# Two lanes of a chunked delta rule: the second lane placed eight stages behind the first

## The chip, the cores and the metric

The kernel runs on one core of one Trainium2 chip. The metric is the device time of one execution in microseconds (us). The engines are named as the profile names them: PE is TensorE (matrix products), PEld its weight loads, DVE is VectorE, ACT is ScalarE, POOL is GpSimd, SP is SyncE (it issues most transfers). L839 means line 839 of the kernel.

## The reference, cut to what matters

The program is a model of two parts on 512 tokens of width 1024: two layers of a first block (feed-forward, a mixer of Fourier, dilated and differential attention, feed-forward), and then one layer of a second block. Only a piece of the second block is touched: the gated delta rule, which runs over the sequence in both directions and adds the two results:

```
def _gated_delta_chunked(q, k, v, g, beta):
    ...
    tmat = lower + jnp.eye(c, dtype=jnp.float32)
    rhs = jnp.concatenate([v * beta[..., None], kb * jnp.exp(g)[..., None]], axis=-1)
    sol = lax.linalg.triangular_solve(tmat, rhs, left_side=True, lower=True, unit_diagonal=True)
    u, w = sol[..., :dv], sol[..., dv:]
    ...
    def step(state, inp):
        qg_i, kg_i, u_i, w_i, qk_i, gl_i = inp
        v_new = u_i - jnp.einsum('bhck,bhkv->bhcv', w_i, state)
        o_i = jnp.einsum('bhck,bhkv->bhcv', qg_i, state) + jnp.einsum('bhij,bhjv->bhiv', qk_i, v_new)
        state = state * gl_i[..., None, None] + jnp.einsum('bhck,bhcv->bhkv', kg_i, v_new)
        return state, o_i
...
    o_fwd = _gated_delta_chunked(q, k, v, g[0], beta[0])
    o_bwd = flip(_gated_delta_chunked(flip(q), flip(k), flip(v), flip(g[1]), flip(beta[1])))
    o = (o_fwd + o_bwd).transpose(0, 2, 1, 3)
```

There are four heads of 128 channels. The two directions share nothing but their inputs and the sum at the end.

## The kernel before, in words

The whole kernel is written as one instruction stream for each engine, and the streams are tied together by semaphores. Each engine takes its instructions in the order of its stream: an instruction whose wait is not met holds up everything behind it on that engine. Most of the program is a long row of weight jobs, each a product of a weight tile of 128 columns with the activations in three passes (L436 to L438); SP loads the weights (L388), ACT makes their high parts (L946, L948) and POOL their low parts (L401).

The delta rule works on chunks of 128 tokens, so a direction has four chunk steps, one after the other, because each needs the state that the one before left. Each direction is a **lane**: lane 0 goes forward (chunk = step), lane 1 backward (chunk = 3 - step). A chunk step is cut into 17 stages, each a block of products on PE for the four heads and what DVE or ACT makes of them:

- stage 0: PE spreads the decay row and the beta row over the partitions (L828, L829) and forms keys by keys (L832) and keys by queries (L834). DVE takes differences (L2033 to L2036), ACT takes three exponentials of them (L1337 to L1339), and DVE multiplies four times (L2041, L2042, L2043, L2045). The first of the four waits for ACT and for L834.
- stage 1: PE transposes (L839), DVE masks and subtracts (L2048, L2049).
- stages 2 to 13: six levels of a triangular inverse by doubling. An even stage is a product (L846), which DVE masks (L2054), and a transpose (L849), which ACT copies (L1342); the odd stage after it is a product of the two (L855), which DVE subtracts (L2056). At the last level the product is L857, and DVE first makes two scaled operands (L2058, L2059) and then subtracts (L2060).
- stage 14 (SOLVE): two products (L862, L864), which ACT copies (L1347, L1348).
- stage 15 (STATE): a product with the state, not in step 0 (L870); DVE subtracts (L2067) and scales the keys (L2068).
- stage 16 (OUTPUT): outputs and state update (L874 to L879); DVE updates the state head by head (L2073; in step 0 a copy, L2076) and adds up the output (L2078).

Each lane has buffers and PSUM banks of its own (LANE, L333; banks 2 to 4 and 5 to 7, and bank 0 or 1 for beta), and semaphores of its own. What the lanes share are the engines. The order of the work on PE, ACT and DVE comes from one generator, lane_stages (L350), which all three streams run through: L799 on PE, L1332 on ACT, L1960 on DVE. Before the change it yields the same stage of both lanes in turn, lane 0 first:

```
            for i in range(4 * STAGES):
                for d in range(2):
                    yield d, i // STAGES, i % STAGES
```

Three other pieces of work hang on the stages of lane 1. Its steps 1 and 2 carry four parts that prepare the memory input of a later cross attention (memory_part, L357): at stages 0 and 8 a transfer of 256 KB issued from ACT's queue (L1367), then short operations on ACT (L1371, L1375) and DVE (L1997, L2004 to L2007). Step 3 of lane 1 carries four Silu operations on ACT (L1344) and, at stages 4 and 8, the squares of two finished outputs on DVE (L1957, L1958). They stay at the same stages of lane 1.

SP and POOL have nothing to do with the lanes. The weights that the next jobs want are loaded and split before the lanes end; after both lanes PE goes on with a sum (L450) and a first job (L436), DVE with the squares of the other two outputs, a norm and L1977, and the following jobs wait for the evacuation at L2012.

Of the kernel before, what the change touches and what calls it, by code (L numbers as in the profile page):

```python
# [213 lines left out]
def build(nc, jobs, x_in, small_in, mem_in, pos_in, rel_in, lam_in, dft_in, hot_in, eye_in, sel_in,  # L214
          window_in, chunk_in, swap_in, rows8_in, out):
    NJ = jobs.shape[0]
    with ExitStack() as ctx:
# [121 lines left out]
        beta_rows = T[0:8, 7]  # L339
        g_rows = pt[0:8, AB]  # L340
        STAGES = 17
        SOLVE, STATE, OUTPUT = 14, 15, 16
        X_DONE = 3 * KT

# [5 lines left out]
        def lane_stages():  # L350


            for i in range(4 * STAGES):
                for d in range(2):
                    yield d, i // STAGES, i % STAGES

        def memory_part(d, s, stage):  # L357

# [57 lines left out]
        def _(pe):  # L416
# [352 lines left out]
            def delta_net():  # L769
# [29 lines left out]
                for d, step, stage in lane_stages():  # L799
                    lane_pe(d, step, stage)  # L800
# [134 lines left out]
        def _(act):  # L935
# [375 lines left out]
            def delta_net():  # L1311
# [20 lines left out]
                for d, s, stage in lane_stages():  # L1332
                    memory_act(d, s, stage)
                    if stage == 0:
                        b0 = ps[2 + 3 * d]
                        act.wait_ge(chunk_terms[d], c.next(f"terms{d}"))
                        act.activation(LANE[d][5], b0[:, :], ACT.Exp)  # L1337
                        act.activation(stats[:, 224 + 8 * d:232 + 8 * d], stats[:, 224 + 8 * d:232 + 8 * d], ACT.Exp)
                        act.activation(LANE[d][4], LANE[d][4], ACT.Exp).then_inc(chunk_act[d], c.up(f"ca{d}"))  # L1339
                    elif stage < SOLVE and stage > 1 and stage % 2 == 0:  # L1340
                        act.wait_ge(turned[d], c.next(f"turned{d}"))
                        act.activation(LANE[d][3], ps[4 + 3 * d][:, :], ACT.Copy).then_inc(turn_copied[d], c.up(f"turn_copied{d}"))  # L1342
                        if (d, s) == (1, 3) and stage < 10:
                            act.activation(pt[:, DG + stage // 2 - 1], pt[:, DG + stage // 2 - 1], ACT.Silu)  # L1344
                    elif stage == SOLVE:
                        act.wait_ge(chunk_mm[d], c.next(f"mm{d}", 16))
                        act.activation(LANE[d][2], ps[2 + 3 * d][:, :], ACT.Copy)  # L1347
                        act.activation(LANE[d][3], ps[3 + 3 * d][:, :], ACT.Copy).then_inc(chunk_act[d], c.up(f"ca{d}"))  # L1348
                        c.up(f"mm{d}", 2 if s else 1)
# [77 lines left out]
        def _(dve):  # L1427
# [485 lines left out]
            def delta_net():  # L1913
# [46 lines left out]
                for d, chunk_step, stage in lane_stages():  # L1960
                    lane_dve(d, chunk_step, stage)
                    memory_dve(d, chunk_step, stage)
                    if (d, chunk_step) == (1, 3) and stage in (4, 8):
                        output_squares(stage // 4)
# [228 lines left out]
```

## Time and profile before

| | |
|---|---|
| time of the kernel before, median of 3 | 3734.37 us (3733.26 to 3742.38) |
| the profiled execution | 3740.04 us, of which the span of its instructions is 3738.3 us |
| mean granted TensorE clock | 0.967 |
| busy in the span | PE 94%, PEld 77%, DVE 43%, ACT 37%, POOL 40% |
| chain of work that ended last | PE 88%, DVE 7%, ACT 2%, issue 2% |

The page gives such shares for the whole program, in which the weight jobs are most of PE's time. What the lanes do has to be read from the timeline of their own stretch. A timeline row has the start in us from the start of the span, the duration, the engine, the line, what is written and read, and how many instructions are merged; where an engine stood idle before a row, the idle time and what released it stand in brackets.

### The profile page before, as it was taken

Reading aid. Unit: us, or ns where it says so; the run is one execution under the profiler, and the core shown is the slowest. Engines: PE = TensorE matmul, PEld = TensorE weight load, DVE = VectorE, ACT = ScalarE, POOL = GpSimd, SP = SyncE. Lnnn points to the kernel's source line nnn. Section 1 sums busy time; section 2 is a strip of 40 time slices with the busy share of each in tenths; the row PEclk is TensorE's granted clock in tenths of the full one; section 3 lists DMA queues with packets and bytes.
Section 4 is the critical chain, followed back from the end, with each engine's and each line's share of the span. In section 5 each row is a group of like instructions: output and inputs, shape, how many; then the busy total and the mean of one; then the engine's idle time right before and its main releaser. Section 6 shows DMA issues by size and latency. Waiting matters only on the chain.

```text
span 3738.3 us, 50030 instructions
## 1 busy us (share of the span) xinstructions
PE 3511.4 (94%) x16516; PEld 2872.7 (77%) x16516; DVE 1597.6 (43%) x2302; ACT 1380.8 (37%) x2387; POOL 1481.7 (40%) x1124
## 2 busy tenths in 40 slices
PE   8999998999999999999989999998897987889997
PEld 6888885778888888878757888886677886558886
DVE  4223525644322432244275442324786665243224
ACT  4223323644322432242346342324463233233222
POOL 4445431354444554454213544444220024224443
PEclk9999998999999999999989999999998998989998
DMA  3223321222222222232112322222120012113222
GB/s 113 98 98 101 116 73 38 69 96 95 96 97 100 97 101 99 97 122 95 57 44 73 107 94 97 96 95 90 51 74 9 10 40 90 45 51 100 97 95 90
DMA packets 87302, 309.08 MB, mean 83 GB/s; under 512 B 9823, under 2 KB 11873, under 8 KB 87060
## 3 DMA queue, kind: packets, MB, share of 16 engines
q1 hardware_dynamic: 82512, 297.96, 23.8%
q10 hardware_dynamic: 4676, 9.62, 0.9%
q8 instruction: 70, 1.15, 0.1%
q14 instruction: 44, 0.36, 0.0%
HBM read 305.36 MB, written 2.17 MB: 82 GB/s over the span
## 4 chain that ended last, share of the span: by engine, by line
PE 88%; DVE 7%; ACT 2%; issue 2%; ACTq 0%; DMA 0%; POOL 0%; DVEq 0%; POOLq 0%; SPq 0%
PE ps L436 26%; PE ps L438 25%; PE ps L437 25%; PE ps L846 1%; PE ps L586 1%; PE ps L855 1%; PE ps L609 1%; PE ps L849 1%; PE ps L916 1%; PE ps L599 1%; PE ps L524 0%; PE ps L755 0%; PE ps L901 0%; DVE x L1733 0%; PE ps L734 0%
## 5 line engine op out<-in xcount | busy, mean ns | idle before, releaser
L401 POOL TENSOR_TENSOR w_lo<-raw,w_hi 128x512 fp32r<-128x512 f32 x1120 | 1481.5, 1328 | 2227.5 <-ACT w_hi L946 1754.3
L436 PE MATMUL ps<-u_hi,w_hi 128*128 128x512 f32 (+1 forms) x2990 | 1177.1, 394 | 36.2 <-DVE u_lo L1722 16.4
L437 PE MATMUL ps<-u_hi,w_lo 128*128 128x512 f32 (+1 forms) x2990 | 1158.0, 387 | 0.0
L438 PE MATMUL ps<-u_lo,w_hi 128*128 128x512 f32 (+1 forms) x2990 | 1157.7, 387 | 0.0
L436 PEld LDWEIGHTS ps<-u_hi,w_hi 128*128 128x128 f32 x2990 | 568.1, 190 | 165.1 <-issue 36.2
L437 PEld LDWEIGHTS ps<-u_hi,w_lo 128*128 128x128 f32 x2990 | 568.0, 190 | 115.4 <-issue 5.8
L438 PEld LDWEIGHTS ps<-u_lo,w_hi 128*128 128x128 f32 x2990 | 567.3, 190 | 114.4
L948 ACT ACTIVATE w_hi<-raw 128x512 fp32r<-128x512 f32 x560 | 352.4, 629 | 764.9 <-PE ps L438 764.3
L436 PE MATMUL ps<-m_hi,w_hi 128*128 128x512 f32 x1344 | 529.5, 394 | 14.9 <-DVE m_lo L1467 11.9
L946 ACT ACTIVATE w_hi<-raw 128x512 fp32r<-128x512 f32 x560 | 350.9, 627 | 514.6 <-PE ps L438 475.3
L437 PE MATMUL ps<-m_hi,w_lo 128*128 128x512 f32 x1344 | 524.9, 391 | 0.0
L438 PE MATMUL ps<-m_lo,w_hi 128*128 128x512 f32 x1344 | 524.8, 390 | 0.0
L1463 DVE TENSOR_TENSOR T<-ps,rs 128x512 f32<-128x512 f32 x284 | 196.2, 691 | 752.8 <-PE ps L438 750.2
L436 PEld LDWEIGHTS ps<-m_hi,w_hi 128*128 128x128 f32 x1344 | 253.7, 189 | 71.1 <-DVE m_lo L1467 9.8
L438 PEld LDWEIGHTS ps<-m_lo,w_hi 128*128 128x128 f32 x1344 | 253.4, 189 | 53.2
L437 PEld LDWEIGHTS ps<-m_hi,w_lo 128*128 128x128 f32 x1344 | 253.8, 189 | 52.2 <-issue 0.2
L1479 DVE SCALAR_TENSOR_TENSOR x<-ps,x 128x512 f32 x112 | 77.5, 692 | 342.6 <-PE ps L438 342.6
L1474 DVE TENSOR_TENSOR T<-T 128x512 f32<-128x512 f32 x110 | 181.6, 1651 | 18.7 <-DVE T L1463 16.0
L971 ACT ACTIVATE m_hi<-T 128x512 f32 (+1 forms) x130 | 82.1, 632 | 277.5 <-DVE T L1474 217.0
L1467 DVE TENSOR_TENSOR m_lo<-T,m_hi 128x512 f32 (+1 forms) x138 | 97.7, 708 | 128.7 <-ACT m_hi L971 116.2
L1463 DVE TENSOR_TENSOR pt<-ps,rs 128x512 f32<-128x512 f32 (+1 forms) x76 | 52.4, 690 | 223.5 <-PE ps L438 223.0
L966 ACT ACTIVATE T<-T 128x512 f32<-128x512 f32 x110 | 69.8, 634 | 20.4 <-DVE T L1463 10.6
(410 smaller groups left out, 2772.7 us busy)
## 6 DMA issues: line engine op xcount, KB each, us to landing
raw<-jobs SPq DMA_DIRECT2D x560, 512.0 KB, 3.3
tab<-vec_dram ACTq DMA_DIRECT2D x8, 448.0 KB, 5.1
x<-x_in SPq DMA_DIRECT2D x4, 512.0 KB, 7.2
out<-x SPq DMA_DIRECT2D x8, 256.0 KB, 2.0
tab<-dft_in ACTq DMA_DIRECT2D x2, 901.0 KB, 4.7
tab<-chunk_in ACTq DMA_DIRECT2D x1, 1024.0 KB, 4.9
tab<-mem_in ACTq DMA_DIRECT2D x4, 256.0 KB, 3.0
tab<-vec_dram ACTq DMA_DIRECT2D x4, 128.0 KB, 7.2
```

What stands on the lines that cost most here:

```text
L401: pool.tensor_tensor(w_lo[:, s, w], raw[:, s, w], w_hi[:, s, w].bitcast(F32), ALU.subtract).then_inc(lo_done[s], 1)
L436: pe.matmul(ps[bank][:, 0:n], w_hi[:, s, w], hi[:, k, 0:n], start=k == ks[0], stop=False)
L437: pe.matmul(ps[bank][:, 0:n], w_lo[:, s, w], hi[:, k, 0:n], start=False, stop=False)
L438: last = pe.matmul(ps[bank][:, 0:n], w_hi[:, s, w], lo[:, k, 0:n], start=False, stop=k == ks[-1])
L946: act.activation(w_hi[:, s, half_of(0)], raw[:, s, half_of(0)], ACT.Copy).then_inc(hi_done[s], 1)
L948: act.activation(w_hi[:, s, half_of(1)], raw[:, s, half_of(1)], ACT.Copy).then_inc(hi_done[s], 1)
L966: act.activation(dst, src, func, bias=bias).then_inc(silu_done, c.up("silu"))
L971: act.activation(tile(m_hi, k), hf if src is None else src, ACT.Copy).then_inc(m_hi_done, c.up("m_hi"))
L1463: dve.tensor_tensor(dst, ps[s][:, :], rs[:, :], ALU.mult).then_inc(evac[s], c.up(f"evac{s}"))
L1467: dve.tensor_tensor(tile(m_lo, k), hf if src is None else src, tile(m_hi, k).bitcast(F32), ALU.subtract).then_inc(m_ready, c.up("m"))
L1474: dve.tensor_tensor(hf, sg, ur, ALU.mult).then_inc(h_done, c.up("h"))
L1479: dve.scalar_tensor_tensor(out=tile(x, k), in0=ps[s][:, :], scalar=scale, in1=tile(x, k), op0=ALU.mult, op1=ALU.add).then_inc(evac[s], c.u ...
```

## The change

BEHIND is 8. In round i the generator yields stage i of lane 0 and stage i - 8 of lane 1, as far as these exist; there are 76 rounds in place of 68. Lane 0 is alone for the first eight rounds and lane 1 for the last eight. In between stage 8 of lane 0 goes with stage 0 of lane 1, stage 16 with stage 8, and stage 0 of the next chunk step with stage 9.

```diff
         STAGES = 17
+        BEHIND = 8
...
-            for i in range(4 * STAGES):
+            for i in range(4 * STAGES + BEHIND):
                 for d in range(2):
-                    yield d, i // STAGES, i % STAGES
+                    at = i - d * BEHIND
+                    if 0 <= at < 4 * STAGES:
+                        yield d, at // STAGES, at % STAGES
```

## Rows read from the trace of the kernel before

**Rows 1.** Table by stretch of the lanes: start:end, length, busy us of each engine, clock

```profile
core 0: us, PE busy (x) PEld busy (x) DVE busy (x) ACT busy (x) POOL busy (x), PEclk, DMA share, GB/s
2820.67:3045.09 224.42, 201.27 (x1600) 193.45 (x1601) 143.58 (x271) 57.65 (x108) 2.48 (x2) 0.94 0.03 8
```

**Rows 2.** Timeline of step 0, one level of the inverse, lane 0 (T) and lane 1 (pt)

```profile
2843.41 0.97 PEld L846 LDWEIGHTS ps<-T 128*128 128x128 f32 x8
2844.30 0.47 PEld L849 LDWEIGHTS ps<-eye,T 128*128 128x128 f32 x4
2845.05 0.60 ACT L1342 ACTIVATE T<-ps 128x512 f32<-128x512 f32 x1 [2.67 <-PE ps L849]
...
2846.07 0.97 PEld L855 LDWEIGHTS ps<-T 128*128 128x128 f32 x8
...
2847.27 0.69 DVE L2056 TENSOR_TENSOR T<-T,ps 128x512 f32<-128x512 f32 x1 [0.64 <-PE ps L855]
2848.01 0.97 PEld L846 LDWEIGHTS ps<-T 128*128 128x128 f32 x8
```

**Rows 3.** Timeline of step 1's end: stages 13 to 16, lane 0 (T) and lane 1 (pt)

```profile
2916.73 0.97 PEld L857 LDWEIGHTS ps<-T 128*128 128x128 f32 x8
...
2917.93 0.69 DVE L2058 TENSOR_TENSOR T<-pt,stats 128x512 f32<-128x512 f32 x1 [0.64 <-PE ps L857]
...
2919.88 0.97 PEld L862 LDWEIGHTS ps<-T 128*128 128x128 f32 x8 [1.16 <-DVE T L2060]
...
2921.68 0.97 PEld L862 LDWEIGHTS ps<-pt 128*128 128x128 f32 x8
...
2924.91 0.97 PEld L870 LDWEIGHTS ps<-pt 128*128 128x128 f32 x8 [0.47 <-ACT pt L1348]
...
2926.11 0.30 PEld L876 LDWEIGHTS ps<-T 128*128 128x128 f32 x2 [0.23 <-DVE T L2068]
...
2929.09 1.12 DVE L2073 SCALAR_TENSOR_TENSOR T<-T,stats,ps 128x128 f32<-128x128 f32 x4 [1.70 <-PE ps L879]
...
2930.13 0.68 DVE L2078 COPY pt<-ps 128x512 f32<-128x512 f32 x1
```

**Rows 4.** Timeline of step 2's start: stages 0 and 1, and the first product of stage 2

```profile
2931.66 0.29 PEld L828 LDWEIGHTS ps<-pt 8*128 8x128 f32 x2
...
2933.75 0.16 DVE L2033 TENSOR_TENSOR stats<-ps,stats 128x4 f32<-128x4 f32 x1 [0.25 <-PE ps L829]
...
2935.62 0.29 PEld L828 LDWEIGHTS ps<-pt 8*128 8x128 f32 x2
...
2936.36 0.69 DVE L2041 TENSOR_TENSOR T<-ps,T 128x512 f32<-128x512 f32 x1 [1.35 <-ACT T L1339]
...
2943.91 0.71 PEld L839 LDWEIGHTS ps<-eye,pt 128*128 128x128 f32 x4 [4.06 <-DVE pt L2045]
...
2945.24 1.78 PEld L846 LDWEIGHTS ps<-T 128*128 128x128 f32 x8 [0.62 <-DVE T L2049]
```

**Rows 5.** Timeline, marks of the run: stages 0, 2 and 8 of step 0, stages 8 and 16 of step 3

```profile
2829.70 0.68 DVE L2045 TENSOR_TENSOR T<-T,ps 128x512 f32<-128x512 f32 x1
...
2836.77 1.78 PEld L846 LDWEIGHTS ps<-T 128*128 128x128 f32 x8 [0.61 <-DVE T L2049]
...
2852.61 0.97 PEld L846 LDWEIGHTS ps<-T 128*128 128x128 f32 x8
...
3017.79 0.97 PEld L846 LDWEIGHTS ps<-T 128*128 128x128 f32 x8
...
3042.41 0.30 PEld L876 LDWEIGHTS ps<-pt 128*128 128x128 f32 x2
```

**Rows 6.** Timeline of step 3: squares of an output on DVE, in lane 1's stage 4

```profile
3011.01 0.68 DVE L1957 TENSOR_TENSOR T<-pt 128x512 f32<-128x512 f32 x1
...
3011.73 0.69 DVE L1958 TENSOR_REDUCE stats<-T 128x4 f32<-128x512 f32 x1
```

**Rows 7.** Timeline of PE in the later cross attention: four transposes after equal pauses

```profile
3225.32 0.66 PE L910 MATMUL ps<-eye,T 128*128 128x128 f32 x4 [2.61 <-DVE T L2093]
...
3251.29 1.12 PE L910 MATMUL ps<-eye,T 128*128 128x128 f32 x4 [2.61 <-DVE T L2093]
```

## The prediction, made before the change was run

> **What bounds the kernel now.** I read the page first: PE is busy 94% of the span and carries 88% of the chain that ended last. That is the weight jobs, which the change leaves alone. So I went to the table by stretch for the lanes alone: 224.42 us, 6.0% of the span, PE busy 201.27 of them [rows 1]. The 23 us in which PE stands still there are the most that any new order could win, and the question is who fills them. That is read from the timeline, stage by stage.
>
> In a level of the inverse one lane's turn is 4.60 us [rows 2]: from lane 0's L846 at 2843.41 to its next one at 2848.01. PE's own work in it, for both lanes, is twice (0.89 for L846, 0.44 for L849, 0.89 for L855), 4.44 us. So **with both lanes at the same stage PE already has 0.16 us of pause in twelve of the seventeen stages**. The pauses stand at stages 13 to 16 and at stages 0 and 1: 1.16, 0.47 and 0.23 us [rows 3], 4.06 and 0.62 us [rows 4], 6.5 us in a chunk step. After the pause of 4.06 us L846 takes 1.78 us in place of 0.97 [rows 4]: PE came back at the lower of its two clock levels, 1.2 in place of 2.4 GHz.
>
> **Delays read from the rows.** A reader of a block of four products starts 1.20 us after the block's start (L855 to L2056, [rows 2]); of four transposes 0.75 (L849 to L1342). PE follows a single DVE instruction 0.74 us after that one's start (L2056 to L846); three in a row take 1.95 (L2058 to L862, [rows 3]), which makes one every 0.60. PE follows an ACT copy of 0.60 at about 0.65, an estimate with a hand-over of 0.05, as no row of the levels waits for ACT alone.
> - Lone lane, one level: L855 0.89 + 0.75 + 0.65 = 2.29 after L846, the next L846 1.20 + 0.74 = 1.94 later: 4.23 us. **A lane alone takes 4.23 us for what both lanes together do in 4.60.**
> - L857 to L862: 1.20 + 1.95 = 3.15. L862 to L870: 3.23, directly from lane 1's rows [rows 3]. L870 to L876: 1.20 + 0.61 + 0.74 = 2.55. L876 to the next step's L828: 2.98 to L2073, 1.04 to L2078, 0.74 to PE: 4.76.
> - L828 to L839: 2.09 to L2033, 2.61 to L2041, three more instructions at 0.60, 0.74: 7.24 [rows 4]. PE's work of stage 0 is 3.96 of these (L828 of lane 0 to L828 of lane 1). L839 to L846: 0.75 + 0.61 + 0.75 = 2.11.
>
> **The change, part by part.** It adds and removes no instruction; it moves the same blocks, and there are three stretches.
>
> *The body*, both lanes at work. A lane in the middle of the inverse takes 4.60 us a level beside another one half a level off, too: its chain of 1.94 + 1.33 + 1.33 is 4.60. Now one lane passes stages 13 to 1 while the other is in its levels, and each round hands PE one of the other's blocks (0.89, or 1.33 with the transposes) to fill a wait. Walking PE's queue, PE waits
> - before L862: 3.15, filled by 0.89 + 0.89: 1.37;
> - before L870: 3.23, filled by 1.78 + 1.33: 0.12;
> - before L876: 2.55, filled by 0.89 + 0.89: 0.77;
> - before the next L828: 4.76, filled by 2.67 + 1.33: 0.76;
> - before L839: 7.24, filled by 3.96 + 0.89: 2.39. Nothing more can come, since the other lane's next L846 needs its L2056, and that stands on DVE behind all of stage 0, whose fourth multiplication ends at 7.10;
> - then 0.16 and 0.18 for that L2056 and for L2049.
>
> That is 5.75 us a lane and 11.5 a chunk step, against 6.5 before: **side by side, one lane's stage 0 hid most of the other's; a stage of the inverse is too short to do that.** With 23.06 us of PE work a lane, 11.5 of pauses and about 0.3 in the levels a chunk step is 57.9 us. From lane 0's stage 8 in step 0 to the same in step 3 are three such steps, less 2.15 for each lane's step 0 (it has no L870 and less of L876) and 0.76 that lane 1's first L828 needn't wait: 168.8 us. Before it was 3017.79 - 2852.61 = 165.2 [rows 5]. Body: +3.6.
>
> *The lead-in*, lane 0 alone. L839 can go at 2829.70 + 0.74, L846 2.11 later, and three lone levels of 4.23 later lane 0 is in stage 8: at 2845.2 in place of 2852.61 [rows 5]. Lead-in: -7.4.
>
> *The run-out.* From lane 0's stage 8 of the last step: 2.09 to lane 1's L828, 7.24 to its L839, 8.04 to lane 0's L857 (7.54 of PE work for both lanes, 0.5 of waits), 3.15 + 3.23 + 2.55 to its L876, 2.67 to lane 1's stage 8: 29.0. From there lane 1 is alone. Its L855 of stage 9 comes 2.70 later (DVE is at lane 0's state first), its next blocks after 2.04 (stage 10), 2.29, 1.94 and 2.29 (L857), then 3.15, 3.23 and 2.55 to its L876: 20.2, and 49.2 in all. The squares on DVE, 1.4 us each [rows 6], cost a pause before; the first now delays lane 0's L2058 by 0.7, the second 0.1: 50.0. Before it was 3042.41 - 3017.79 = 24.6 [rows 5]. Run-out: +25.4. What follows lane 1's last L876 (its state, the two last squares, the norm, L1977) is unchanged and waits for lane 1, so all of it arrives late.
>
> Sum: -7.4 + 3.6 + 25.4 = +21.6 us.
>
> *The clock.* Before, each step had a slow start; the first level of step 0 took 6.64 us (2836.77 to 2843.41, [rows 2, 5]) in place of 4.60, 2.0 more, and the body's 165.2 holds three such. The lead-in keeps one: PE has 0.44 us of work in the 4.7 us before its L846: +2.0. For the seven later pauses of 2.39 us the nearest rows are pauses of 2.61 us, after which four transposes took 0.66 us once and 1.12 another time [rows 7]: bounds 0 and 7 x 2.0 = 14, and I take 3, near the lower end, as the pause is shorter. In the run-out PE has work for half of the time, in pauses of at most 2.3 us; lower bound 0, upper bound the lower clock throughout, 0.9 us for each block of 0.89 on the lone path, 10 us; I take 0, since its levels have pauses of 1.05 us, far from rows 7.
>
> *Edits at nothing.* The four transfers of lane 1's memory parts go out from ACT's queue at the same stages of lane 1, two stages ahead of their readers, 3.0 us to land by the page; a stage 0 beside them covers that, or 4.6 us of a level. Without that cover ACT would stand, and with it the copies of both lanes, by some 3 us. Their DVE operations fall behind lane 1's own and cost 0.1 us at most in the walk. Silu's table load comes after the last exponential, as before. SP's and POOL's queues hold nothing of the lanes. A gain from lane 0's early end can't come: PE's next job stands behind lane 1 in its stream.
>
> So I forecast +26.6 us. The profiled execution took 3740.04 us, 1.7 more than its span, and would take 3766.6; the median is 5.7 us below the profiled execution, and I put the forecast on it: **3761 us**.
>
> **Rivals.**
> 1. *Not slower: the other lane covers every wait.* If DVE's stage 0 didn't stop the other lane, PE would run through the body: three times 47 us, less 3.6 for the blocks that step 0 lacks, 27.7 us under the old 165.2. Lead-in -5.4; the run-out, without 6 us of pauses, +19.4. Sum -13.7, 3721 us. For it speaks that PE is busy only 90% of the lanes' time; against it, that L2056 stands behind L2045 in DVE's one stream. It decides at a wait before L839 of under 1 us.
> 2. *The clock falls in every pause and in the lone stretch.* +21.6 + 2 + 14 + 10: 3782 us. For it speaks one of rows 7, against it the other. The Trainium skill says on its page "TensorE: Matmul & The Clock Gate", section "A second HAM failure mode: psum-queue depth-cycling", that short idle times between groups of matmuls can come often enough to let the clock swing between its levels; by that rule this rival would hold, and the levels of rows 2, with only 0.16 us of pause, don't test it.
> 3. *The lanes close up,* in that lane 1 catches up or the generator feeds the streams differently, so that nothing changes: 3734 us. All three streams run through the same generator and each has its fixed order, so I see no way but a misread diff.
>
> **How the numbers follow.** The forecast with its small clock terms has 0.75, rival 2 has 0.13, rival 1 has 0.07, rival 3 has 0.02; 0.03 is left for a run-out that is half as long. A measurement of this kernel can tell about 0.3%, 11 us, from no change. The forecast and rival 2 lie beyond it, rival 1 just beyond it on the other side, and a part of it, rival 3 and the halved run-out inside: faster 0.05, same 0.07, slower 0.88. The low end, 3747, is the walk with no clock terms and 9 us of error in its waits; the high end, 3778, is short of rival 2 by little and leaves out about 0.2 with rivals 1 and 3.
>
> **What would show it.** Right: seven waits before L839 of about 2.4 us where there were four of 3.8 to 4.06; L1977 some 25 us later; the lanes' stretch at some 251 us with a lower busy share; lane 0's stage 8 of step 0 about 5 us earlier; lane 1 alone for about 20 us at the end. Wrong: a body under 160 us, which is rival 1; rows of 1.78 us for L846 through the lone levels, which is rival 2; a lane 1 that ends within 10 us of its old place.

## The result, and the profile of the changed kernel

| | before | after |
|---|---|---|
| time, median | 3736.01 us (3733.26 to 3742.38, 4 runs) | 3778.89 us (3776.41 to 3779.12, 4 runs) |
| ratio after / before, 95% interval | | 1.0113 [1.0099, 1.0128] |
| the profiled execution, its span | 3740.04, 3738.3 us | 3778.93, 3777.1 us |
| first product of the lanes to the sum after them (L450; after: L453) | 224.42 us [rows 1] | 263.71 us |
| mean granted TensorE clock in that stretch | 0.94 [rows 1] | 0.88 |

The change costs 1.1%, 42.9 us in the medians; 26.6 were forecast. The lanes' own stretch is 39.3 us longer, and what follows it 2.0 us shorter (691.25 in place of 693.21). So the whole question lies in the lanes.

First the table by stretch of the changed kernel: start:end, length, busy us of each engine, the granted clock, DMA share and GB/s. Row 1 is the lanes, row 2 the end of the lead-in and lane 1's first stage 0, row 3 the body's first 27 us, row 4 a stretch behind a pause in the body, row 5 the run-out.

```profile
2822.14:3085.85 263.71, 220.80 (x1600) 206.21 (x1601) 142.44 (x271) 57.69 (x108) 2.49 (x2) 0.88 0.02 7
2832.00:2866.00 34.00, 27.68 (x116) 24.48 (x116) 9.28 (x19) 3.60 (x7) 0.00 (x0) 0.50 0.00 0
2866.50:2893.50 27.00, 22.82 (x188) 21.39 (x188) 16.20 (x30) 5.88 (x11) 0.00 (x0) 1.00 0.00 1
2893.50:2897.50 4.00, 3.84 (x20) 3.84 (x21) 2.77 (x5) 0.18 (x1) 0.00 (x0) 0.57 0.00 0
3030.00:3081.00 51.00, 37.77 (x305) 34.66 (x304) 27.40 (x52) 13.52 (x22) 0.00 (x0) 1.00 0.00 1
```

The same 1600 products occupy PE for 220.80 us in place of 201.27 [rows 1]: 19.5 of the 39.3 us are not waiting but products that run at the lower clock level. Row 2 is the striking one: 34 us at 0.50 (1.2 GHz), of which PE is busy 27.68. In the run-out (row 5) PE is busy for a smaller share, 37.77 of 51, and the clock is 1.00.

Then the timeline of the changed kernel; its lines stand 3 behind those of before (L831 is L828, L842 is L839, L849 is L846, L852 is L849, L858 is L855, L2059 is L2056, L2048 is L2045).

```profile
2831.92 0.42 PEld L842 LDWEIGHTS ps<-eye,T 128*128 128x128 f32 x4 [2.77 <-DVE T L2048]
2834.20 1.78 PEld L849 LDWEIGHTS ps<-T 128*128 128x128 f32 x8 [1.86 <-DVE T L2052]
...
2840.74 1.78 PEld L849 LDWEIGHTS ps<-T 128*128 128x128 f32 x8 [1.07 <-DVE T L2059]
...
2853.81 1.78 PEld L849 LDWEIGHTS ps<-T 128*128 128x128 f32 x8 [1.07 <-DVE T L2059]
...
2862.03 1.83 PEld L837 LDWEIGHTS ps<-pt 128*128 128x128 f32 x8
2863.74 1.83 PEld L858 LDWEIGHTS ps<-T 128*128 128x128 f32 x8
2866.73 0.42 PEld L842 LDWEIGHTS ps<-eye,pt 128*128 128x128 f32 x4 [1.16 <-DVE pt L2048]
...
2890.18 0.97 PEld L858 LDWEIGHTS ps<-pt 128*128 128x128 f32 x8
...
2892.92 0.68 DVE L2048 TENSOR_TENSOR T<-T,ps 128x512 f32<-128x512 f32 x1
2893.52 0.68 DVE L2059 TENSOR_TENSOR pt<-pt,ps 128x512 f32<-128x512 f32 x1
2893.66 0.66 PEld L842 LDWEIGHTS ps<-eye,T 128*128 128x128 f32 x4 [2.50 <-DVE T L2048]
2894.30 1.83 PEld L849 LDWEIGHTS ps<-pt 128*128 128x128 f32 x8
...
2916.10 0.30 PEld L832 LDWEIGHTS ps<-T,pt 8*128 8x128 f32 x2
2916.52 0.97 PEld L835 LDWEIGHTS ps<-pt 128*128 128x128 f32 x8
2917.41 1.59 PEld L837 LDWEIGHTS ps<-pt 128*128 128x128 f32 x8
...
3031.60 0.97 PEld L849 LDWEIGHTS ps<-T 128*128 128x128 f32 x8
...
3066.02 0.97 PEld L849 LDWEIGHTS ps<-pt 128*128 128x128 f32 x8 [1.07 <-DVE pt L2059]
...
3070.31 0.97 PEld L849 LDWEIGHTS ps<-pt 128*128 128x128 f32 x8 [0.97 <-DVE pt L2059]
...
3081.63 0.50 PEld L879 LDWEIGHTS ps<-pt 128*128 128x128 f32 x2 [1.64 <-DVE pt L2071]
```

**Lead-in.** Lane 0 alone takes 6.53 us a level (2834.20 to 2853.81 are three) with L849 at 1.78 us each time, and reaches its stage 8 31.67 us after the first product. Before it took 31.94 (2820.67 to 2852.61, [rows 1, 5]), beside lane 1. The forecast had 5.4 us of gain here; 0.3 came. The low level lasts into lane 1's stage 0, whose products (L837, then lane 0's L858) still take 1.83.

**Body.** The wait that the walk of PE's queue gave as 2.39 stands there as 2.50, and the trace names L2048, the last multiplication of lane 0's stage 0, as what ended it. Lane 1 could not fill it: its L858 has started at 2890.18, but the reader L2059 stands on DVE right behind L2048, and its next product L849 stands on PE behind L842. The clock falls in two ways. Twice the fall comes behind that wait (L849 at 2894.30 takes 1.83, and again at 2951.6); the third wait of 2.50, at 3040.91, has none behind it. Three times it comes in stage 0 itself, with no long pause ahead of it: at 2917.4, 2975.6 and 3005.9, during or within 1.3 us behind the eight spreading products of 8 rows (L831, L832). From lane 0's stage 8 of step 0 to that of step 3: 177.8 us; 165.2 before [rows 5].

**Run-out.** From 3031.60 to lane 1's L879 at 3081.63: 50.0 us, the walk's number, with lone levels of 4.29 at the higher clock; 24.6 before [rows 5]. Then L879 to the sum at 3085.85 takes 4.22, 2.68 before (3042.41 to 3045.09, [rows 1, 5]), since the clock has fallen again.

### The profile page after: what moved, and what is told of

Read it like the earlier page. It is cut to its first block, busy times and chain, and to the rows that moved or that the text cites. A ratio compares the mean times of both kernels' runs of the same rounds, so it can differ in the third digit from the quotient of the medians.

```text
span 3777.1 us, 50033 instructions
## 1 busy us (share of the span) xinstructions
PE 3530.2 (93%) x16516; PEld 2885.8 (76%) x16516; DVE 1596.3 (42%) x2302; ACT 1380.9 (37%) x2387; POOL 1482.2 (39%) x1124
## 4 chain that ended last, share of the span: by engine, by line
PE 88%; DVE 7%; ACT 2%; issue 2%; ACTq 0%; DMA 0%; POOL 0%; DVEq 0%; POOLq 0%; SPq 0%
PE ps L439 25%; PE ps L441 25%; PE ps L440 25%; PE ps L849 1%; PE ps L589 1%; PE ps L612 1%; PE ps L858 1%; PE ps L852 1%; PE ps L602 1%; PE ps L919 0%; PE ps L527 0%; PE ps L758 0%; PE ps L904 0%; DVE x L1736 0%; PE ps L737 0%
```

## The experiments

All were timed in turns with the kernel before on the same chip. A **filler** is a transpose of the identity into a PSUM bank that nobody needs at that point: 0.11 us of PE at the higher clock, in the order of PE's stream, so that it runs where PE would wait. It leaves every result as it was.

### Fillers in the lead-in's first two stages

```diff
+                    if (d, step) == (0, 0) and stage < 2:
+                        for n in range(12 if stage == 0 else 10):
+                            pe.transpose(ps[5][:, 0:P], ident, ident)
```

> The changed kernel with 22 more transposes of the identity on PE, into a bank that lane 1 doesn't use yet, in the two waits of lane 0's first stages 0 and 1 (12 and 10 of them); their results are read by nobody. Theory A: in the changed kernel the lone lead-in ran at the lower clock only because it began at it, and a lone lane holds the level it has. Then the three lone levels take about 4.28 us each, as in the run-out, in place of 6.53, and lane 1's first stage 0 about 4 in place of 7.1: 10 to 12 us less than the changed kernel, about 3767 us. Theory B: a lone lane is too little work for the higher clock wherever it stands; the levels fall back to 6.5 us after the added work and the time stays within 3 us of the changed kernel's, about 3779.

Measured: 3774.43 us (3773.26 to 3774.82), ratio 1.0102 [1.0085, 1.0119]. The lone levels now take 4.28 us in place of 6.53, L852 (the L849 above) 0.97 in place of 1.78:

```profile
2832.00 0.97 PEld L852 LDWEIGHTS ps<-T 128*128 128x128 f32 x8 [0.66 <-DVE T L2055]
...
2836.28 0.97 PEld L852 LDWEIGHTS ps<-T 128*128 128x128 f32 x8 [0.97 <-DVE T L2062]
...
2844.85 0.97 PEld L852 LDWEIGHTS ps<-T 128*128 128x128 f32 x8 [0.97 <-DVE T L2062]
```

Lane 0 is in stage 8 after 24.79 us, where the walk had 24.57. So a lone lane goes at the walk's pace if the clock is up when it starts. Only part of that arrives at the end, as other falls come in the body and at the end of the run-out: the time is between the two expectations, and the 10 to 12 us of theory A did not come.

### A pause of 5.4 us in the run-out

Lane 1's step 3, stage 8: one pair of squares on DVE is done three more times, ahead of what lane 1 waits for.

```diff
+                    if (d, chunk_step) == (1, 3) and stage == 8:
+                        for n in range(3):
+                            output_squares(2)
```

> The changed kernel with the squares of lane 1's last stage 8 made three times more (4.3 us of DVE ahead of lane 1's subtraction of stage 9), so that PE pauses some 5 us in the middle of the lone run-out. Theory A (a lone lane holds the level it has): the levels after the pause take about 6.5 us and stay there to the end, 4.3 + 8 to 10 us, about 3792. Theory B (the run-out holds the higher clock by itself): one slow level, 4.3 + 2 us, about 3785.

Measured: 3782.59 us (3779.54 to 3792.49), ratio 1.0132 [1.0115, 1.0149]. The time is near theory B. In the profiled execution the first half of the level after the pause is slow, and then the clock is back:

```profile
3067.33 1.78 PEld L849 LDWEIGHTS ps<-pt 128*128 128x128 f32 x8 [5.41 <-DVE pt L2062]
3068.98 0.87 PEld L852 LDWEIGHTS ps<-eye,pt 128*128 128x128 f32 x4
3071.00 0.97 PEld L858 LDWEIGHTS ps<-pt 128*128 128x128 f32 x8 [1.15 <-DVE pt L2060]
```

So the same lone rhythm that stayed at 1.2 GHz through the lead-in left it within one level here. One of the four runs took 3792.49, where theory A had put it; that run has no trace, so whether it stayed there is not shown. The rhythm of a lone lane holds neither level for certain. What decides in the single case remains open.

### BEHIND of 1 and of 2

```diff
-        BEHIND = 8
+        BEHIND = 1
```

> BEHIND = 1: one lone round at either end. If the loss is that of lone rounds and goes with their number, it is an eighth of 43 us, about 3741. If what the rounds of stage 0 meet in the other lane decides, the boundary stages of both lanes lie side by side and the time comes out within 5 us of before on either side, 3731 to 3741, with no wait for L842 over 3 us.

> BEHIND = 2: two lone rounds at either end. By the number of lone rounds: a quarter of 43 us, about 3747. By a walk through the queues as in the prediction: some 9 us of pauses a chunk step against 6.5 before and 11.5 at eight behind, a body about as long as before, and little for the lone rounds, since they are stages 0 and 1, and 15 and 16: 3735 to 3743.

Measured: 3751.26 us (3747.32 to 3756.02), ratio 1.0039 [1.0025, 1.0053] with 1, and 3754.12 (3752.87 to 3754.52), ratio 1.0046 [1.0029, 1.0063] with 2. The loss does not go with the number of lone rounds: one gives 15 us and two 18, eight 43. Leaving the common stage alone costs more than ten us. Both expectations missed in both runs; the walk of the queues had put two behind at 3735 to 3743. The stretches of the lanes, with one round and with two:

```profile
2824.66:3059.22 234.56, 207.20 (x1600) 197.53 (x1601) 142.94 (x271) 57.56 (x108) 2.50 (x2) 0.93 0.03 8
2820.30:3060.20 239.90, 212.14 (x1600) 201.41 (x1600) 143.11 (x271) 57.42 (x108) 2.48 (x2) 0.91 0.02 8
```

They are 10.1 and 15.5 us longer than in [rows 1], and PE is busy 5.9 and 10.9 us longer with the same 1600 products. So over half of the loss is products at the lower clock, for which these expectations had no term. Neither was run with its waits filled, so their walks are not tested apart from the clock.

### The changed kernel with fillers in PE's waits

```diff
+                    at = 17 * step + stage
+                    lone = at < 8 if d == 0 else at >= 60
+                    n = {1: 18, 14: 9, 16: 4, 0: 2 if step else 0}.get(stage, 0)
+                    if lone:
+                        n = {0: 0, 1: 20, 2: 12, 14: 18, 15: 10, 16: 12}.get(stage, 7)
+                    for i in range(n):
+                        pe.transpose(ps[1 - d][:, 0:P], ident, ident)
```

> The changed kernel with transposes of the identity, read by nobody, in every wait of PE in the lanes' stretch (2 to 20 of them, sized a little under the wait; they go to the beta bank of the other lane, which is free there). The queues and their waits stay as they are, only PE is hardly ever idle. If the part of the loss that the prediction missed is the lower clock, no block of the lanes after the start runs at it, the stretch is the prediction's walk without clock terms, 246 us, and the time about 3757 us. If the walk itself is too short, the time stays above 3768.

Measured: 3766.14 us (3763.39 to 3767.49), ratio 1.0073 [1.0054, 1.0092], 12.8 less than the changed kernel. With more work for PE the kernel is faster: what the fillers keep is the clock. The lanes' stretch is 251.04 us, 5 more than the walk, and the time lies between the two that were expected. Three falls are left in the body, all in stage 0, although no pause of over 0.6 us is near ahead of them. The first of them (L839 here is a spreading product, L842 the wide block behind it):

```profile
2930.19 0.29 PEld L838 LDWEIGHTS ps<-pt 8*128 8x128 f32 x2 [0.51 <-DVE pt L2088]
...
2931.75 0.30 PEld L839 LDWEIGHTS ps<-T,pt 8*128 8x128 f32 x2
2932.17 1.49 PEld L842 LDWEIGHTS ps<-pt 128*128 128x128 f32 x8
```

### The kernel before with fillers in its wait of 4 us

```diff
+                    if d == 1 and stage == 1:
+                        for i in range(32 if step else 26):
+                            pe.transpose(ps[0][:, 0:P], ident, ident)
```

> The kernel before with 26 to 32 such transposes in the one long wait of each chunk step, ahead of lane 1's L839. If the slow start of each step is the lower clock after that wait, each step is 1.1 to 2.4 us shorter: 3728 to 3732 us. If the filler only gets in the way, no change or slower: 3736 to 3741.

Measured: 3729.53 us (3725.12 to 3736.26, 10 runs), ratio 0.9978 [0.9968, 0.9988]. The falls after that wait [rows 4] are gone, the stretch is 217.40 in place of 224.42. The products behind it in step 1 (L842 and L849 are L839 and L846):

```profile
2883.58 0.42 PEld L842 LDWEIGHTS ps<-eye,pt 128*128 128x128 f32 x4 [0.57 <-DVE pt L2048]
2884.91 0.97 PEld L849 LDWEIGHTS ps<-T 128*128 128x128 f32 x8 [0.91 <-DVE T L2052]
```

This version beats both kernels, the one before by 0.2%.

### Fillers from the lead-in's second level on

```diff
+                    if (d, step) == (0, 0) and 3 <= stage < 8:
+                        for i in range(5):
+                            pe.transpose(ps[1][:, 0:P], ident, ident)
```

> The changed kernel with 5 transposes of the identity ahead of each of lane 0's stages 3 to 7 in the lone lead-in, and none ahead of stages 1 and 2. Theory A (the lone levels stay at the lower clock because PE pauses twice in each): the second and third level, or at the latest lane 1's first stage 0, are back at the higher clock, 5 to 9 us less than the changed kernel, 3770 to 3774. Theory B (the level at entry decides, whatever fills the pauses): lane 1's first stage 0 still takes 7.1 us, 3779 to 3782.

Measured: 3769.39 us (3763.60 to 3770.03), ratio 1.0078 [1.0058, 1.0099]. The pause before the first level is as in the changed kernel, and the clock does fall; with five fillers in the waits of the levels it is back within a level (L852 is L849):

```profile
2827.66 0.42 PEld L845 LDWEIGHTS ps<-eye,T 128*128 128x128 f32 x4 [2.77 <-DVE T L2051]
2829.97 1.78 PEld L852 LDWEIGHTS ps<-T 128*128 128x128 f32 x8 [1.89 <-DVE T L2055]
...
2836.16 0.97 PEld L852 LDWEIGHTS ps<-T 128*128 128x128 f32 x8 [0.47 <-DVE T L2062]
```

So the fall comes with the waits of 2.77 and 1.89 us ahead of the first level, and with the waits of about 1.1 us, twice a level, left open, the changed kernel did not climb out of it. That it cannot is not shown: in the changed kernel with its spreading products on 128 rows (below) the same lone levels, with no filler, were slow for two levels and a half and then back (L853 and L859 are L849 and L855 of before):

```profile
2847.04 0.87 PEld L853 LDWEIGHTS ps<-eye,T 128*128 128x128 f32 x4
2849.06 0.97 PEld L859 LDWEIGHTS ps<-T 128*128 128x128 f32 x8 [1.15 <-DVE T L2059]
```

### Stage 1 of lane 0 ahead of lane 1's multiplications, in the kernel before

The walk blames DVE's order for the waits at stage 0. Here stage 0 is cut in two on DVE (0.5 is its four multiplications), and lane 0's stage 1 comes ahead of lane 1's four; from there lane 1 is one stage behind to the end of the step.

```diff
-            for i in range(4 * STAGES):
-                for d in range(2):
-                    yield d, i // STAGES, i % STAGES
+            for s in range(4):
+                for d, stage in ((0, 0), (0, 0.5), (1, 0), (0, 1), (1, 0.5), (0, 2), (1, 1)):
+                    yield d, s, stage
+                for stage in range(3, STAGES):
+                    yield 0, s, stage
+                    yield 1, s, stage - 1
+                yield 1, s, STAGES - 1
...
```

> The kernel before with no lone rounds, but lane 0's stage 1 put on DVE ahead of lane 1's four multiplications of stage 0, lane 0's stage 2 on PE ahead of lane 1's stage 1, and lane 0 one stage ahead until the step's end. If DVE's order at stage 0 is what makes PE's long wait, the wait of 4.06 us is split into pieces under 2 us and each step is 1 to 3 us shorter: 3724 to 3732 us. If not, no change: 3733 to 3740; if lane 0's end of the step is delayed by lane 1 as at one round behind, slower by up to 10.

Measured: 3742.40 us (3728.42 to 3748.36, 10 runs), ratio 1.0009 [0.9996, 1.0022]: no difference, and not the 1 to 3 us a step that were expected of splitting the wait. The wait of 4.06 [rows 4] does shrink, and another opens at the end of the step, where lane 1 is now the last with nothing beside it:

```profile
2949.14 0.97 PEld L852 LDWEIGHTS ps<-T 128*128 128x128 f32 x8 [1.75 <-DVE T L2056]
...
2951.53 0.42 PEld L845 LDWEIGHTS ps<-eye,pt 128*128 128x128 f32 x4 [1.04 <-DVE pt L2052]
...
2992.00 0.30 PEld L882 LDWEIGHTS ps<-pt 128*128 128x128 f32 x2 [2.38 <-DVE pt L2075]
```

The three waits of 1.75, 1.04 and 0.60 (the last before lane 1's L852) replace 4.06 and 0.62; the 2.38 (before L876, in the line numbers of before) stands where [rows 3] have 0.47 and 0.23. One stage apart is a small version of eight: cover for stage 0 is paid for at stages 14 to 16.

### The spreading products on 128 rows

Falls without a long pause were left over. In the changed kernel and in its filled version all of them stand at or behind the products with 8 rows of weights. They can be made on 128 rows with zeros in the other 120, at the same 0.22 us each.

```diff
+        wide8 = pt[:, 28:30].rearrange("p a n -> p (a n)")
...
-                        pe.matmul(b0[:, h], rows8[:, (4 * d + h) * P:(4 * d + h) * P + P], g_rows[:, cs], start=True, stop=True)
+                        pe.matmul(b0[:, h], wide8[:, (4 * d + h) * P:(4 * d + h) * P + P], pt[:, AB, cs], start=True, stop=True)
```

(the beta product in the same way; ACT zeroes wide8 long before the lanes.) Three kernels have it: the changed one, the changed one with fillers, and the one before with fillers.

> The changed kernel with the eight spreading products of stage 0 on 128 rows in place of 8 (the other rows of the weights are zero, so the values are the same, and a product takes 0.22 us as before). Theory A: the thin products themselves let the clock fall. Three of the five falls to 0.50 in the body of the changed kernel come 1 to 2 us behind the last thin product, with a pause of only 0.7 us before them; with 128 rows these three are gone, and the lanes' stretch is 3 to 6 us shorter: 3773 to 3776. Theory B: only the share of time in which PE stands still counts. The falls stay, as many and in the same places, and the time is 3777 to 3780.

> The changed kernel with its pauses filled (run before at 3766.14) and the spreading products on 128 rows. In the filled kernel all three falls of the body come behind the thin products, with no pause of over 0.6 us in the 6 us ahead of them. Theory A: none is left, the body takes the walk's 168.8 us in place of 172.5, and the time is 3761 to 3763. Theory B: three or so stay, and the time is 3765 to 3767.

> The kernel before with its pause of 4 us filled (run before at 3729.53) and the spreading products on 128 rows. Its lanes have one fall left, at their start. Theory A: that one starts behind the thin products of the first stage 0 and goes, 2 us less: 3727 to 3728. Theory B: it is the pause before the lanes, and the time stays at 3729 to 3731.

Measured: 3773.96 us (3768.97 to 3776.10), ratio 1.0096 [1.0078, 1.0114]; 3763.17 (3759.67 to 3764.40), ratio 1.0066 [1.0049, 1.0083]; 3727.37 (3724.79 to 3730.14, 11 runs), ratio 0.9976 [0.9967, 0.9984]. All three times are where theory A put them (the second 0.2 us beside), but the intervals of the pairs with 8 and 128 rows overlap, so the traces have to carry it, and in the first they show another path than expected. In the changed kernel on 128 rows the falls in stage 0 are gone; but five of seven waits before its stage 1 are now followed by a fall, two without the edit, and the last stages of lane 1 run at the lower clock too. Its lanes take 262.91 us, only 0.8 less: 3 to 6 less were expected, and most of what this kernel gains lies behind the lanes, in what the edit does not touch. So its time came out as forecast by luck. The clean pair is the filled one, where only the rows of the spreading products differ: the lanes go from 251.04 to 246.58 us, and no fall is left behind their first 3.3 us. In the kernel before with fillers they go from 217.40 to 215.90. The table by stretch: the first row is the whole of the lanes of the changed kernel with both edits, the second and third its parts, the fourth the lanes of the kernel before with both.

```profile
2822.75:3069.33 246.58, 236.10 (x1971) 222.76 (x1972) 142.37 (x271) 57.71 (x108) 2.49 (x2) 0.99 0.02 8
...
2822.75:2826.00 3.25, 3.22 (x15) 3.25 (x16) 0.00 (x0) 0.63 (x2) 2.49 (x2) 0.52 0.02 5
2826.00:3069.33 243.33, 232.88 (x1958) 219.52 (x1957) 142.37 (x271) 57.08 (x106) 0.00 (x0) 1.00 0.02 8
...
2817.97:3033.87 215.90, 202.05 (x1722) 196.44 (x1722) 143.28 (x271) 57.66 (x108) 2.49 (x2) 0.99 0.03 8
```

That is the changed kernel at the full clock: 246.58 us for the lanes, where the walk had 224.42 + 21.6 = 246.0.

The rows of weights are not the whole of it. In the kernel before with its wait filled and the products still on 8 rows, both lanes' spreading products stand in every step, and after the lanes' start no fall comes behind them: the blocks behind those at 2871.33 and 2875.29 take 0.97. In the changed kernel three of the six stages 0 that begin at the higher clock have no fall in them either. What else it takes is open.

### The same waits filled with products of 8 rows

```diff
-                    for i in range(n):
-                        pe.transpose(ps[1 - d][:, 0:P], ident, ident)
+                    for i in range(n // 2):
+                        pe.matmul(ps[1 - d][:, 0:P], rows8[:, 0:P], ident[0:8, 0:P], start=True, stop=True)
```

> The kernel of e10_filled_wide with the same waits of PE filled for as long, but with products on 8 rows (0.22 us each) in place of transposes on 128 rows (0.11 us each), half as many. PE is busy as long as there. Theory A, thin products do not hold the clock: it falls again and again, the lead-in's levels run at 0.50, and the time is that of the changed kernel or over it, 3774 to 3785. Theory B, only standing still counts: the clock stays up, and the time is 3761 to 3767.

Measured: 3785.99 us (3785.07 to 3789.19), ratio 1.0138 [1.0116, 1.0160]: the slowest of all, 22.8 us over its twin with transposes and 1 us beyond what theory A gave. The same 24 us in the two traces, first this kernel, then the twin with fillers of 128 rows:

```profile
2830.50:2854.50 24.00, 24.00 (x100) 21.21 (x98) 4.35 (x7) 1.79 (x3) 0.00 (x0) 0.50 0.00 1
```

```profile
2830.50:2854.50 24.00, 21.87 (x181) 20.22 (x181) 10.37 (x21) 3.61 (x7) 0.00 (x0) 1.00 0.00 1
```

With thin fillers PE is busy, by the profile's modelled ends, for all of the 24 us, and the clock is 0.50 throughout; with wide ones it is busy for 21.87, and the clock is 1.00. That falsifies "only standing still counts". The two fillers differ in more than their rows (products of two passes here, transposes there); the pair above, with the spreading products on 8 and on 128 rows, differs in the rows of one and the same product.

## Why the prediction was wrong

The sign came as forecast, and so did what the new order does to the queues; what the clock does was sized far too small. The time is 3778.89, just outside the range of 3747 to 3778 and 17.9 over the point. By its steps:

| part of the lanes | before | walk | all waits filled, 128 rows | changed kernel |
|---|---|---|---|---|
| first product to lane 0's stage 8 | 31.94 | 24.57 | 23.84 | 31.67 |
| to the same in step 3 | 165.2 | 168.8 | 170.0 | 177.8 |
| to lane 1's last L876 | 24.6 | 50.0 | 50.05 | 50.03 |
| to the sum after the lanes | 2.68 | 2.68 | 2.68 | 4.22 |
| sum | 224.42 | 246.0 | 246.58 | 263.71 |

**The walk of the queues was right.** The column with the clock held up differs from it by at most 1.2 us in any part. With that column against the kernel before, the order gains 8.1 us in the lead-in (7.4 forecast), loses 4.8 in the body (3.6) and 25.4 in the run-out, for the reasons given: a lone lane goes at nearly the pace of two, and a stage of the inverse cannot cover stage 0. The kernel before holds slow stretches of its own, though. With filled waits and 128 rows the lanes take 215.90 us in the kernel before and 246.58 in the changed one, so the order alone costs 30.7; holding the clock up is worth 8.5 us in the kernel before and 17.1 in the changed one, and 30.7 + 17.1 - 8.5 is the 39.3 (an estimate, as the fillers of the two differ in number and place). The waits before L842 were 2.50 in the three of seven where stage 0 ran at the full clock (2.39 forecast). The forecast laid them to DVE's order alone; PE's own stream, with L842 ahead of the other lane's L849, holds that product back as well, and no run tells the two apart. That rival 1's condition did not hold was right too.

**The clock terms were too small.** 263.71 - 246.58 = 17.1 us, where 5 were put:

- "The lead-in keeps one: +2.0" is the step that failed most: it measured 7.8 (31.67 - 23.84). One slow level was read off a kernel in which the other lane's work comes right behind the pause [rows 2, 5]. Alone, with waits of about 1.1 us twice a level, the lane did not climb out of the low level for 34 us, and that reached into lane 1's stage 0. Why it stays so long in one execution and not in another is open.
- "The body: 3, near the lower end": 7.8 (177.8 - 170.0), inside the bounds of 0 and 14. The nearest rows of pauses [rows 7] were the wrong place to look for three of the five falls: these came at the thin products, which the prediction took for work like any other.
- "The run-out: 0" was right up to lane 1's last L879, the place where the forecast feared up to 10. The 1.5 us came behind it, in the last products.

So rival 2 was half true, and in the other place: the rows of 1.78 us through the lone levels, named as its mark, are there in the lead-in and not in the run-out. Its 3782 is nearer to the measured time than the forecast, but by luck: its 26 us of clock were 2, 14 and 10 in the three stretches, and 7.8, 7.8 and 1.5 were measured. Its rule from the Trainium skill (page "TensorE: Matmul & The Clock Gate", section "A second HAM failure mode: psum-queue depth-cycling"), that short idle times between groups of matmuls let the clock swing, does not decide it here: with idle times of about 1.1 us in both, the lead-in stayed at 0.50 for 34 us and the lone levels of the run-out at 1.00. The same page of the Trainium skill says in its section "What's actually happening" that the clock is set by how busy PE has been recently; the row with 24.00 us of 24.00 busy at 0.50 differs from that, if busy is what the profile counts with its modelled ends.

**The step from the profiled execution to the median** added the rest, 5.6 us. The profiled execution of before lay 5.7 us over the median of its three runs, and the forecast took that off; the profiled execution of after lies on its median (3778.93 and 3778.89). In the later runs the kernel before had medians of 3736.17 to 3738.65. On the profiled execution itself the forecast is 3766.6 against 3778.93: 12.3 short, which is the clock.

## What to carry to other kernels

Two chains that share engines in lock step cover each other's longest stage; shifted apart, that stage meets a short one and the lone ends are paid in full, and a walk of the queues tells how much, here to 1.2 us a part once the clock was held up. The clock has to be priced apart from it: price a stretch with one chain alone at both levels over its whole length, and at a fall look at the products ahead of it, not only at the pause. Where a wait cannot be closed, wide useless products in it can keep the clock up (0.2% on the kernel before), and products with few rows of weights can be padded with zeros at no cost in PE time. What the padding gives has to be measured: 4.5 us of the lanes in the filled changed kernel, 0.8 without fillers, and 1.5 in the filled kernel before.

## What was not expected of the hardware

- Fillers of 8 rows in PE's waits left the granted clock at 0.50 over 24.00 us in which PE had no pause by its modelled ends; fillers of 128 rows, mostly zeros, in the same waits gave 1.00 (3785.99 and 3763.17 us).
- At the start of the lanes eight spreading products run at the low level in all fourteen kernels, but for the last with 128 rows. In the ten kernels with 8 rows the wide product behind them still takes 1.78 us; in the four with 128 rows it takes 0.97 (L843 below, from the changed kernel with fillers and 128 rows).

```profile
2825.69 0.40 PEld L840 LDWEIGHTS ps<-T,pt 128*128 128x128 f32 x2
2826.01 0.97 PEld L843 LDWEIGHTS ps<-pt 128*128 128x128 f32 x8
```

- The same lone levels ran at 1.00 in the run-out (4.29 us each) and at 0.50 in the lead-in (6.53) of one execution. Why the run-out climbed back after a pause of 5.4 us, and the lead-in did not after 2.8 but did with spreading products on 128 rows, was not settled.
